# Up-projection of a convolutional feed-forward as seven half-size block products, with an unrolled feed-forward stage and three down-projection accumulators

**Profiler page.** The page is one execution under the profiler, slowest core; times in us unless marked ns, Lnnn a source line. Parts: engine busy times, 40 slices in busy tenths (PEclk is TensorE's granted clock), DMA queues, the critical chain, the costliest instruction groups (busy, mean ns, idle before and its releaser), DMA issues. The chain is left out here.

```text
span 1508.5 us, 23936 instructions
## 1 busy us (share of the span) xinstructions
PE 1399.0 (93%) x8912; PEld 789.1 (52%) x8912; DVE 797.6 (53%) x1601; ACT 468.4 (31%) x761; POOL 276.9 (18%) x329
## 2 busy tenths in 40 slices
PE   2699999889999889899989999999999999999986
PEld 1355555445555434345446664466644666546642
DVE  8566766737556737585524543235432445314457
ACT  3312222137556721041114441034420343202322
POOL 6301100134243303222200110001000010100117
PEclk9999999989999988999999999999999999999998
DMA  7111101038578758530024221021210122101002
GB/s 231 42 29 47 38 30 33 12 87 147 109 145 163 141 119 272 185 123 11 4 61 141 60 66 43 0 71 54 83 42 0 55 70 83 42 0 43 15 15 104
DMA packets 183355, 113.66 MB, mean 75 GB/s; under 512 B 83199, under 2 KB 168143, under 8 KB 183015
## 3 DMA queue, kind: packets, MB, share of 16 engines
q1 hardware_dynamic: 183279, 112.65, 28.3%
HBM read 83.77 MB, written 10.15 MB: 62 GB/s over the span
## 5 line engine op out<-in xcount | busy, mean ns | idle before, releaser
L1790 PE MATMUL PS<-all_HT,all_WS 128*128 128x344 f16 x3168 | 465.5, 310 | 6.7 <-issue 4.9
L1790 PEld LDWEIGHTS PS<-all_HT,all_WS 128*128 128x128 f16 x3168 | 310.7, 98 | 162.1 <-issue 8.6
L1800 PE MATMUL PS<-all_WS,ffn_HG 128*128 128x512 f16 x608 | 182.3, 379 | 3.6 <-POOL ffn_HG L1951 1.9
L468 PE MATMUL PS<-all_WS,all_HT 128*128 128x512 f16 x768 | 173.5, 383 | 4.8 <-SPq L422 4.8
L1951 POOL TENSOR_TENSOR ffn_HG<-ffn_PRD,ffn_HG 128x1032 f32 (+1 forms) x22 | 47.2, 2146 | 653.8 <-ACT ffn_HG L1923 653.8
L1911 ACT ACTIVATE ffn_C<-PS,all_CW,all_CWS 128x1032 f32<-128x1032 f32 x44 | 53.0, 1205 | 359.0 <-PE PS L1790 359.0
L829 PE MATMUL PS<-all_WS,all_HT 128*128 128x384 f16 x768 | 134.0, 333 | 2.8 <-SPq L722 2.8
L468 PEld LDWEIGHTS PS<-all_WS,all_HT 128*128 128x128 f16 x768 | 75.8, 99 | 91.0 <-SPq L422 5.2
L1800 PE MATMUL PS<-ffn_WD,ffn_HG 128*128 128x512 f16 x304 | 115.2, 379 | 0.0
L829 PEld LDWEIGHTS PS<-all_WS,all_HT 128*128 128x128 f16 x768 | 73.9, 99 | 55.2 <-issue 4.4
L1800 PEld LDWEIGHTS PS<-all_WS,ffn_HG 128*128 (+1 forms) x608 | 59.5, 98 | 76.9 <-issue 6.0
(11 more groups left out here) (237 smaller groups left out, 1877.8 us busy)
## 6 DMA issues: line engine op xcount, KB each, us to landing
ffn_SU<-in_w_up SPq DMA_DIRECT2D x42, 512.0 KB, 5.0
ffn_SD<-in_w_down SPq DMA_DIRECT2D x22, 512.0 KB, 3.5
all_STG<-in_w_in SPq DMA_DIRECT2D x32, 256.0 KB, 3.4
all_STG<-in_w_in SPq DMA_DIRECT2D x32, 192.0 KB, 3.3
samples_KC<-in_cache_k_win SPq DMA_DIRECT2D x24, 256.0 KB, 4.3
all_HRES<-in_x_prompt SPq DMA_DIRECT2D x8, 512.0 KB, 8.2
out<-attention_QKV SPq DMA_DIRECT2D x64, 64.0 KB, 1.7
all_STG<-in_w_out SPq DMA_DIRECT2D x8, 512.0 KB, 4.4
```

Source lines behind the costliest of these rows:

```text
L468: mm = nc.tensor.matmul(Z(p, s)[:n], HT[:, a, k, s * P:s * P + n], WS[:, slot, b, k, :], start=(k == 0 and (a, b) == (0, 0)), stop=(k == K ...
L1790: mm = nc.tensor.matmul(U(x)[:, third], UW[:, u, a, k, x * P:(x + 1) * P], HT[:, b, k, third * T3:(third + 1) * T3], start=(k == 0 and (a, ...
L1800: mm = nc.tensor.matmul(DB[u][:rows, half], HG[:, a, l, ds(t * P, rows)], WD[b][:, l, half * 512:(half + 1) * 512], start=(l == 0 and (a, ...
```

**Old kernel.**

| | us |
|---|---|
| time, median of 3 runs (lowest to highest) | 1511.51 (1507.1 to 1512.18) |
| the profiled execution, span | 1508.5 |
| TensorE busy (share of the span) | 1399.0 (93%) |
| VectorE busy | 797.6 (53%) |
| ScalarE busy | 468.4 (31%) |
| GpSimd busy | 276.9 (18%) |

**Computes.**

```python
D_MODEL, SEQ, DEC_BATCH, D_FF, CONV_W = 1024, 1024, 8, 2816, 3

def conv_ffn(h, prefix, w_up, conv_w, conv_b, w_down):
    T = h.shape[1]
    u = h @ w_up                                   # (T, 1024) @ (1024, 5632)
    up = jnp.concatenate([prefix.astype(u.dtype), u], axis=1)
    c = conv_b + sum(conv_w[j] * up[:, j:j + T] for j in range(CONV_W))
    a, g = jnp.split(c, 2, axis=-1)
    return (a * jax.nn.gelu(g)) @ w_down, up[:, T:]

def channel_and_embed(h, mix, p, prefix, ...):
    h1 = layer_norm(ALPHA * h + mix, ln1_g, ln1_b)
    f, conv_state = conv_ffn(h1, prefix, w_up, conv_w, conv_b, w_down)
    e = jax.nn.sigmoid(h1 @ w_ple_gate) * (p @ w_ple_proj)
    return layer_norm(ALPHA * h1 + f + e, ln2_g, ln2_b), conv_state
```

**Change tried.** The up-projection of a chunk is written as a 2x2 block product (input features in two halves, `a` and `g` channels as the two halves of the outputs, prompt rows in two halves of 512) and made by a Strassen scheme with seven products of 4 contraction blocks, 128 channels and 512 columns. GpSimd makes four sums of weight blocks for each chunk (`S1` to `S4`); the four sums of the activations (`TH`) are made once, in the mixer stage. ScalarE copies partial sums out of PSUM between products (`UC3`), and VectorE adds the other partial products to them. The 8 sample columns are no longer columns of the product: they have narrow products of their own (`sample_up`) and a summing matmul. The feed-forward stage is unrolled, and the down-projection has three PSUM buffers.

```diff
+        NU = 2 * 2 * 7 * 4 * P
+        FLAT = WS[:].rearrange("p a b k n -> p (a b k n)")
+        UW = FLAT[:, 0:NU].rearrange("p (u a s k n) -> p u a s k n", u=2, a=2, s=7, k=4)
+        SDOWN = FLAT[:, NU:].bitcast(F32)
+        SPARE = FLAT[:, NU // 2:NU // 2 + 8192].bitcast(F32).rearrange("p (h s n) -> p h s n", h=2, s=4)
+        TH = MT[:].rearrange("p a k n -> p (a k n)").rearrange("p (a s k n) -> p a s k n", a=2, s=4, k=4)
...
+            UP = STG[:, 0:2].rearrange("p a (s k n) -> p (a s) k n", s=2, n=P)
+            US = SPARE[:, 0].rearrange("p s (k n) -> p s k n", n=P)
+            TF = SPARE[:, 1]
+            SAVE = (STG[:, 4], STG[:, 5], STG[:, 2], STG[:, 3])
+            HALF = NT // 2
+            SAVE_AFTER = (5, 6, 9, 10)
...
+                    def save(t):
+                        act.wait_ge(wlo, BASE + SAVE_AFTER[t])
+                        act.wait_ge(lo_ready, BASE + t + 1)
+                        nc.scalar.activation(SAVE[t], TB.rearrange("p b n -> p (b n)"), ACT.Copy, scale=S_ACT).then_inc(saved, 1)
+
+                    def t_high(t):
+                        act.wait_ge(t_ready, BASE + t - HALF + 1)
+                        nc.scalar.activation(th(0, t), TF.rearrange("p s (k n) -> p (s k) n", n=P), ACT.Copy).then_inc(t_hi, 1)
...
+                    def diff(t):
+                        pool.wait_ge(t_diff, BASE + t - HALF + 1)
+                        nc.gpsimd.tensor_tensor(TF[:, 2], TF[:, 1], SAVE[t - HALF][:, 0:512], ALU.subtract)
+                        nc.gpsimd.tensor_tensor(TF[:, 3], SAVE[t - HALF][:, 512:D], TF[:, 1], ALU.subtract).then_inc(t_ready, 1)
...
+                    def diff(t):
+                        dve.wait_ge(saved, BASE + HALF)
+                        if t > HALF:
+                            dve.wait_ge(t_lo, BASE + t - HALF)
+                        nc.vector.scalar_tensor_tensor(TF[:, 0], TB[:, 0], S_ACT, SAVE[t - HALF][:, 0:512], ALU.mult,
+                                                       ALU.subtract).then_inc(t_half, 1)
+                        dve.wait_ge(t_half, BASE + t - HALF + 1)
+                        nc.vector.scalar_tensor_tensor(TF[:, 1], TB[:, 1], S_ACT, TF[:, 0], ALU.mult, ALU.subtract).then_inc(t_diff, 1)
+
+                    def t_low(t):
+                        dve.wait_ge(t_hi, BASE + t - HALF + 1)
+                        nc.vector.tensor_tensor(th(1, t), TF.rearrange("p s (k n) -> p (s k) n", n=P), th(0, t),
+                                                ALU.subtract).then_inc(t_lo, 1)
...
+            A11, A12, A22, S1, S2, S3, S4, A21 = range(8)
+            T1, T2, T3, T4 = range(4)
+            DB = (PS[:, 6:8], PS[:, 0:2], PS[:, 3:5])
+            TILE_DB = (0, 1, 2, 0, 1, 2, 0, 2)
...
+            def X(c):
+                return PS[:, 3 * (c % 2)]
+
+            def W(c):
+                return PS[:, 3 * (c % 2) + 1]
+
+            def YB(c):
+                return PS[:, 3 * (c % 2) + 2]
...
-                    def up(c, u, l, final):
-                        for x, ready in ((0, a_ready), (1, g_ready)):
-                            if x == 0:
-                                pe.wait_ge(su_free, BASE + c + 3)
-                            pe.wait_ge(conved, BASE + 2 * c + x - 1)
-                            pe.wait_ge(s_conved, BASE + 2 * c + x - 1)
-                            pe.sem_inc(pe_go, 1)
-                            for third in range(3):
-                                for k in range(KD):
-                                    for a, b in PASSES:
-                                        mm = nc.tensor.matmul(U(x)[:, third], UW[:, u, a, k, x * P:(x + 1) * P],
-                                                              HT[:, b, k, third * T3:(third + 1) * T3],
-                                                              start=(k == 0 and (a, b) == (0, 0)), stop=(k == KD - 1 and (a, b) == (1, 0)))
-                            mm.then_inc(ready, 1)
...
+                    def part_product(out, u, s, rhs, ks=range(4), start=True, stop=True, more=False):
+
+                        for k in ks:
+                            for a, b in PASSES:
+                                mm = nc.tensor.matmul(out, UW[:, u, a, s, k], rhs(b, k), start=(start and k == ks[0] and (a, b) == (0, 0)),
+                                                      stop=(stop and k == ks[-1] and (a, b) == (1, 0)), skip_group_check=more)
+                        return mm
+
+                    def sample_up(u):
+
+                        def parts(lhs, s, out, first, final):
+                            for r in range(2):
+                                for j in range(4):
+                                    k = 2 * r + j // 2
+                                    mm = nc.tensor.matmul(out(PS[32 * j:32 * j + 2 * NB, 6, 0:2 * P]), lhs[:, k].rearrange("p a n -> p (a n)"),
+                                                          UW[:, u, j % 2, s, k], start=(first and r == 0), stop=(final and r == 1))
+                        parts(HTS, slice(A11, S1 + 1, S1 - A11), lambda o: o.rearrange("p (x n) -> p x n", x=2), True, False)
+                        parts(HTS[:, 4:8], A12, lambda o: o[:, 0:P], False, False)
+                        return parts(HTD, A22, lambda o: o[:, P:2 * P], False, True)
+                    def up(c):
+                        u, g = c % 2, group_of(c)
+                        if c:
+                            pe.wait_ge(uw_lo, 2 * c)
+                        if c >= 2:
+                            pe.wait_ge(a_done, c - 1)
+                        if c % SLOTS < 2 and g:
+                            pe.wait_ge(added, NT * g)
+                        part_product(X(c), u, A11, lambda b, k: HT[:, b, k, 0:HS]).then_inc(p1, 1)
+                        if c >= 2:
+                            pe.wait_ge(c21_done, c - 1)
+                        part_product(YB(c), u, S3, lambda b, k: TH[:, b, T3, k]).then_inc(p7, 1)
+                        pe.wait_ge(snap_a, c + 1)
+                        part_product(X(c), u, S2, lambda b, k: TH[:, b, T2, k], start=False, more=True).then_inc(p6, 1)
+                        if c >= 2:
+                            pe.wait_ge(s_done, c - 1)
+                        part_product(W(c), u, A12, lambda b, k: HT[:, b, 4 + k, 0:HS]).then_inc(p2, 1)
+                        pe.wait_ge(snap_b, c + 1)
+                        part_product(X(c), u, S1, lambda b, k: TH[:, b, T1, k], start=False, more=True).then_inc(p5, 1)
+                        if g:
+                            pe.wait_ge(acc_done, g)
+                        if c:
+                            pe.wait_ge(zp_ready, c)
+                        sample_up(u).then_inc(s_parts, 1)
+                        pe.wait_ge(snap_d, c + 1)
+                        part_product(X(c), u, S4, lambda b, k: HT[:, b, 4 + k, HS:SEQ], start=False, more=True).then_inc(p3, 1)
+                        pe.wait_ge(zp_ready, c + 1)
+                        pe.wait_ge(c11_done, c + 1)
+                        for x in range(2):
+                            mm = nc.tensor.matmul(W(c)[:, x * NB:(x + 1) * NB], ZP[:, x * P:(x + 1) * P], SUMS[:], start=True, stop=True)
+                        mm.then_inc(s_sum, 1)
+                        pe.wait_ge(c22_done, c + 1)
+                        part_product(YB(c), u, A22, lambda b, k: TH[:, b, T4, k], start=False, more=True).then_inc(p4, 1)
...
+                    def down(g):
+                        c, n = GROUPS[g][-1], len(GROUPS[g])
+                        pe.wait_ge(lo_ready, c)
+                        pe.wait_ge(wd_lo, c)
+                        tile_part(0, DB[0], range(n - 1), n)
+                        pe.wait_ge(s_done, c)
+                        tile_part(1, DB[1], range(n - 1), n)
+                        pe.wait_ge(lo_ready, c + 1)
+                        pe.wait_ge(wd_lo, c + 1)
+                        for t in range(2):
+                            tile_part(t, DB[t], (n - 1,), n).then_inc(downed, 1)
+                        pe.wait_ge(s_done, c + 1)
+                        tile_part(2, DB[2], range(n), n).then_inc(downed, 1)
...
+                    def up_high(c, sums):
+                        u = c % 2
+                        if c >= 2:
+                            act.wait_ge(p4, c - 1)
+                        if sums:
+                            act.wait_ge(f_sums, c)
+                            nc.scalar.activation(UW[:, u, 0, S1:S4 + 1], F[:, S1:S4 + 1], ACT.Copy, scale=S_W).then_inc(f_hi, 1)
+                        else:
+                            act.wait_ge(f_in, 48 * c)
+                            nc.scalar.activation(UW[:, u, 0, A11:A22 + 1], F[:, A11:A22 + 1], ACT.Copy, scale=S_W).then_inc(f_hi, 1)
+
+                    def gelu(c):
+                        act.wait_ge(g_done, c + 1)
+                        act.wait_ge(s_done, c + 1)
+                        nc.scalar.activation(C[:, 1], C[:, 1], ACT.Gelu_apprx_tanh).then_inc(gelu_done, 1)
+
```

(171 more changed lines are left out.)

417 lines of the change are left out of this document (184 added, 233 removed).

**Estimate beforehand.** TensorE was taken to set the feed-forward pace. From 1511.5 us: 19 saved on chunks, 4 added for copy waits, 2.5 for the last group, 1.5 for mixer sums, 1.5 off for the third buffer: about 1499 us, range 1478 to 1522.

**After the run.** The kernel needs nearly the same time, 0.3% more.

With the change the kernel takes 1512.03 us (median of 15 runs, 1506.56 to 1517.9) against 1509.67 us before in the same comparison: a ratio of 1.003, 95% interval 1.0017 to 1.0044. It is slower by 0.3%, and 1499 us had been forecast. The profiled execution has a span of 1513.0 us.

The account below looks back on a forecast made before the run.

Parts of the forecast that it names:

- the forecast gain: Feed-forward up-projection: less TensorE work per chunk, 0.9 us saved each, 19 us over 22 chunks.
- TensorE's chunk: Up-projection: 84 matmuls of 512 columns replace 144, 18.4 us; with sample products and summing matmuls 20.3 instead of 21.2 us.
- The narrow sample products: Up-projection: 24 narrow matmuls for the sample columns cost TensorE an extra 1.5 us a chunk.
- Waits for PSUM copies: Up-projection: TensorE waits some for copies out of PSUM, about 0.2 us a chunk, 4 us in all.
- The serial loop of VectorE and ScalarE: Feed-forward chunk: alternating steps, VectorE about 14 us, ScalarE about 4, plus small operations and handoffs: 19 to 21 us.
- The strongest way to the other side: Feed-forward: VectorE and ScalarE loop takes about 22 us, TensorE waits in each chunk, near 1530 us; chance of slower 0.22.
- The third PSUM buffer: Down-projection: a third PSUM buffer saves 1 or 2 us in all.
- The last group's wait for gate and split: Last group of four chunks: about 8 us of down-projection covers the gelu, gate and split tail; 2 to 3 us waiting.
- The stage in front: Mixer stage: its extra sums cost 1 or 2 us at its end.

**Why the prediction was wrong.**

The prediction said faster, 1499 us; the kernel became slower by 0.3%, 1512 us. The main cause of the measured outcome: the chunks of the up-projection are no longer paced by TensorE but by a closed chain of VectorE and ScalarE steps of 21.5 us, about as long as TensorE's chunk had been before (21.2 us); about 2.2 us of it are VectorE instructions held up by GpSimd's. TensorE's saving of 1.8 us a chunk is spent waiting, 28.8 us in 18 waits for the copy of a partial sum out of PSUM; two of these were followed by products at a lower granted clock, 3.4 us more. That explains why the forecast gain did not come. The 0.3% itself is not placed: in the profiled pair the feed-forward stage is no longer than before (723.8 us against 725.3), and the longer time lies in front of it.

- TensorE's chunk was to fall from 21.2 to 20.3 us. The direction was right, and the saving was even understated: a chunk without waits takes 19.35 us. The narrow sample products were put at 1.5 us and measured 0.76 us.
- Waits for PSUM copies were put at about 0.2 us a chunk, 4 us in all. This is the step that failed: the loop of VectorE and ScalarE was forecast at 19 to 21 us beside 20.3 us of TensorE's work, and 21 alone would have meant 0.7 us a chunk, yet the sum took TensorE as the pace. The wait was 1.6 us in a chunk inside a group, 28.8 us in all. With one product halved (about 1.3 us of TensorE's work a chunk left out) the kernel still took 1512.2 us and the wait grew to 49.7 us, so TensorE's length no longer sets the time.
- The serial loop of VectorE and ScalarE was put at 19 to 21 us a chunk. It was seen, but mis-sized: it measured 21.5 us. It was summed from durations of the kernel before, in which GpSimd did one short job a chunk. The change gives GpSimd four weight sums more, and VectorE instructions that meet a GpSimd instruction last longer: two taps of 512 columns 1.65 and 0.98 us instead of 0.74 and 0.75, the low half of the down-projection's weights 2.33 us instead of 1.22, as it took in the kernel before and where it began with GpSimd idle. The GpSimd instruction that this one meets, the low half of the gated product, was there before too; new is that VectorE's order puts the two side by side. Taken off the 21.5 us, these 2.25 us leave about 19.2 (an estimate), inside the forecast's 19 to 21: what was missing from the sum is the meeting with GpSimd. No run took away the low half's 1.11 us alone. With the sums cut to 2 of 128 columns the loop fell to 20.34 us and the kernel to 1488.9 us, 1.4% faster than before (ratio 0.9858, 0.9828 to 0.9888); the feed-forward stage of the profiled execution was 20.9 us shorter (702.9 us). So the added sums cost about 21 us of 1512 by their effect on that loop (in that run four of the seven products work on constant weights; TensorE's work is the same).
- The strongest way to the other side was named as this loop at about 22 us a chunk, with 1530 us. The mechanism was the one that came. The time was too long: the loop takes 21.5 us, and it binds only inside a group of chunks; the first chunk after each of the three down-projections between the groups takes 19.35 us, the second about 20.7.
- The place at which TensorE waits is not the cause. With the copy put ahead of the weight rounding on ScalarE, the wait for it fell to 4.4 us, came back at later handoffs, and the time stayed at 1512.4 us. Shortening the chain helps: with the low half of the down-projection's weights moved into a stretch where VectorE waits for ScalarE, the kernel took 1506.6 us (ratio to before 0.9977, 0.996 to 0.9994). By then the chain went through TensorE and that copy, and with both orders changed the kernel took 1502.3 us, 0.5% faster than before (ratio 0.9952, 0.9933 to 0.9971).
- Smaller terms. The third PSUM buffer was to save 1 or 2 us in all; with it and the unrolled loop, which no run parts, each of the first two down-projections takes 63.7 us instead of about 65. The last group's wait for gate and split is 4.1 us, against 1.9 us before; 2 to 3 us more had been forecast. The stage in front costs TensorE more, where 1 or 2 us had been forecast: it waits 3.8 us there for GpSimd and ScalarE, 0.4 us before. What that is worth in the median stays open: the feed-forward stage began between 780.8 and 792.2 us in profiles of kernels that are the same up to there, so a single pair (783.2 and 789.2 us) can't price it.

**What to carry to other kernels.**

Where a change takes work off the pacing engine and gives the others new steps that must alternate, sum the closed chain of those steps for one period, with handoffs, and compare it with the new period of the pacing engine; shares of busy time (62% for VectorE here) don't show it. Take the durations in that sum as they will be beside the new neighbours: work added on GpSimd can lengthen VectorE's, and so can an order that puts two old instructions side by side. When a wait is found, first ask whether the chain behind it goes round without the waiting engine: then a shorter chain helps, and moving the wait does not until the chain runs through it. Here the earlier copy gave nothing alone and about 4 us on top of the shorter chain.

**What the runs showed of the hardware.**

VectorE instructions with two inputs in SBUF (the on-chip memory beside PSUM) and GpSimd instructions that read SBUF ran hardly at all side by side here; the later one's time in the trace includes its waiting. GpSimd's subtraction ran from 1042.15 to 1044.30 us; VectorE's low half of the weights, begun at 1043.05, ended at 1045.38, 1.08 us after it, and took 1.22 us where it began with GpSimd idle. The tap of 1.65 us ended 0.54 us after GpSimd's instruction had (1049.31), and took 0.74 us where GpSimd summed 2 of 128 columns only. A tap that reads PSUM took 0.74 us (from 1049.78) under a running GpSimd instruction. It goes the other way too: with both orders changed, a weight sum of GpSimd that often takes 1.27 us took 1.64 us when it began under the weights' low half. From that run's timeline:

```profile
1060.58 1.22 DVE L2148 SCALAR_TENSOR_TENSOR ffn_WD<-all_WS,ffn_WD 128x1024 f16<-128x1024 f32 x1
...
1061.28 1.64 POOL L2082 TENSOR_TENSOR ffn_F<-ffn_F 128x512 f32<-128x512 f32 x1 [1.15 <-DMA ffn_F<-in_w_up]
```

The Trainium skill, on the page SBUF — State Buffer, section "SBUF: two separate sides", says that the port pair which VectorE and GpSimd share is an exclusive lock, held for the whole instruction by whichever starts first, where VectorE has two SBUF inputs and GpSimd reads SBUF. The trace agrees, with the 1.08 us above.

TensorE's granted clock fell after waits, though not after each. With one product halved, seven products of twelve matmuls that began after 2.6 to 5.2 us of idle time took 4.1 to 4.5 us, at mean granted clocks of 0.60 to 0.64; others that began after up to 3.05 us took the usual 2.75 us, at full clock.
